# Moving four modulation rows to earlier projection groups, and two loads of the state recurrence to the job that uses them

**Profile.** One profiled execution on the slowest core, in us unless ns is written; L12 is line 12 of the kernel. 1 busy time (PEld: TensorE's weight loads), 2 busy tenths in 40 slices (PEclk: granted clock), 3 DMA queues, 4 the chain that ended last, 5 costly groups with the idle time before them and its releaser, 6 DMA issues.

```text
span 2705.9 us, 48153 instructions
## 1 busy us (share of the span) xinstructions
PE 2600.9 (96%) x20256; PEld 2507.4 (93%) x20256; DVE 1874.8 (69%) x2519; ACT 1115.2 (41%) x1381; POOL 228.6 (8%) x190
## 2 busy tenths in 40 slices
PE   7999989989999999899999999999999999999999
PEld 5799988889999999899999999999899888899999
DVE  7865767676766675679975566654487888897563
ACT  1033545455334334444443344444444444434432
POOL 0000000000000000000466620001100000000000
PEclk9999999999999999999999999999999999999999
DMA  9965546456778886478776776655565554465654
GB/s 406 424 240 156 177 145 208 158 178 199 260 274 278 274 276 215 134 253 275 263 228 214 216 216 182 184 183 180 164 199 174 151 158 135 146 188 172 207 179 133
DMA packets 243462, 568.13 MB, mean 210 GB/s; under 512 B 17424, under 2 KB 21520, under 8 KB 228784
## 3 DMA queue, kind: packets, MB, share of 16 engines
q1 hardware_dynamic: 233776, 530.33, 60.4%
q0 software_dynamic: 9472, 34.74, 3.5%
HBM read 550.85 MB, written 14.16 MB: 209 GB/s over the span
## 4 chain that ended last, share of the span: by engine, by line
PE 80%; DVE 9%; DVEq 3%; DMA 3%; ACT 3%; issue 2%; SPq 0%; POOL 0%; ACTq 0%
PE pair L1798 71%; DVE wlo L1277 3%; DMA wraw<-ada_wT_dram 2%; ACT whi L1272 2%; PE pair L1370 1%; DVE wraw L1253 1%; PE pair L1804 1%; PE pair L1791 1%; DVEq L338 1%; PE bank L499 1%; PE bank L1370 1%; PE states_in L1375 1%; PE states_in L1097 0%; PE states_in L684 0%; DMA ob_f<-lru_scratch 0%
## 5 line engine op out<-in xcount | busy, mean ns | idle before, releaser
L1277 DVE TENSOR_TENSOR wlo<-wraw,whi 128x1024 fp32r<-128x1024 f32 x777 | 979.6, 1267 | 660.7 <-ACT whi L1272 638.7
L1272 ACT ACTIVATE whi<-wraw 128x1024 fp32r<-128x1024 f32 x777 | 819.3, 1059 | 1350.1 <-PE pair L1798 815.4
L1798 PE MATMUL pair<-h_hi,whi 128*128 128x256 f32 x3936 | 1137.3, 289 | 20.7 <-DVE h_lo L426 9.1
L1798 PE MATMUL pair<-h_lo,whi 128*128 128x256 f32 x3936 | 1121.9, 285 | 0.0
L1798 PE MATMUL pair<-h_hi,wlo 128*128 128x256 f32 x3936 | 1121.2, 285 | 0.0
L1798 PEld LDWEIGHTS pair<-h_hi,whi 128*128 128x128 f32 x3936 | 762.7, 194 | 40.4 <-issue 34.5
L1798 PEld LDWEIGHTS pair<-h_lo,whi 128*128 128x128 f32 x3936 | 762.7, 194 | 0.7
L1798 PEld LDWEIGHTS pair<-h_hi,wlo 128*128 128x128 f32 x3936 | 761.7, 194 | 0.0
L1253 DVE SCALAR_TENSOR_TENSOR wraw<-wraw,cb 128x2048 f32<-128x2048 f32 x96 | 221.2, 2306 | 51.1 <-DMA wraw<-ada_wT_dram 50.0
L1798 PE MATMUL pair<-hid_hi,whi 128*128 128x256 f32 x768 | 218.5, 284 | 0.0
L1798 PE MATMUL pair<-hid_hi,wlo 128*128 128x256 f32 x768 | 217.3, 283 | 0.0
(11 more groups left out here) (443 smaller groups left out, 3279.4 us busy)
## 6 DMA issues: line engine op xcount, KB each, us to landing
wraw<-w_in_dram SPq DMA_DIRECT2D x312, 512.0 KB, 3.7
wraw<-ada_wT_dram SPq DMA_DIRECT2D x96, 1024.0 KB, 5.7
wraw<-ffn_up_dram SPq DMA_DIRECT2D x192, 512.0 KB, 3.8
wraw<-ffn_down_dram SPq DMA_DIRECT2D x96, 512.0 KB, 4.6
wraw<-w_out_dram SPq DMA_DIRECT2D x64, 512.0 KB, 4.1
wfour<-w_in_dram SPq DMA_DIRECT2D x16, 1024.0 KB, 13.6
wraw<-proj_a_dram SPq DMA_DIRECT2D x32, 512.0 KB, 5.1
wraw<-proj_b_dram SPq DMA_DIRECT2D x32, 512.0 KB, 4.8
```

The source lines that it names most:

```text
L1272: sc.activation(whi[:, r, 0:w], wraw[:, PLACE[z], 0:w], ACT.Copy).then_inc(hi_ready, 1)
L1277: ve.tensor_tensor(wlo[:, PLACE[z], 0:w], wraw[:, PLACE[z], 0:w], whi[:, r, 0:w].bitcast(F32), ALU.subtract).then_inc(lo_ready, 1)
L1798: ins = te.matmul(pair[:, o, :], w[:, at_w + o * P:at_w + (o + 1) * P], x, start=(k == 0 and o % 2 == 0 and t == 0), stop=(k == last and t ...
```

**Timings so far.**

- median of three runs: 2707.67 us (2705.41 to 2709.2)
- profiled execution, its own time / its span: 2707.67 us / 2705.9 us
- mean granted clock of TensorE: 0.982
- busy TensorE matmul / VectorE / ScalarE / GpSimd: 96% / 69% / 41% / 8%
- share of the chain that ended last: TensorE / VectorE / DMA: 80% / 9% / 3%

**Computes.**

```python
mod = (c_act @ ada_w[l] + ada_b[l])[:, None, :]             # 6 x 2048 values
sh1, sc1, g1, sh2, sc2, g2 = jnp.split(mod, 6, axis=-1)
h = rmsnorm(x, norm1_g[l]) * (1.0 + sc1) + sh1
y = token_mixer(h, ...)       # z = h @ w_in, split into q, k, v, gates, lx, ly, ga, gb; attention, RG-LRU
x = x + g1 * y                # g1: the 16 rows ("columns" 32 to 47 of mod) that the change moves
...
proj = rms_norm(x, w) @ w_in_2                               # second block: q, k, v, a_gate, u, z, g_a, g_s
bu_re = jnp.einsum('blgh,gph->blgp', u, B_re)                # the state inputs: u times B
...                                                          # complex recurrence over the 256 tokens
_, _, s_re, s_im = lax.associative_scan(combine, (a_re, a_im, b_re, b_im), axis=1)
```

**Change tried.** The 16 ada rows 32 to 47 lay behind the second slot of q0 to q3 and of ly0 to ly3 (slot index 1) and behind slots 1 and 3 of lx0 to lx3. Now they lie behind slots 1 and 3 of k1 and v1, and behind slot 1 alone of each q, lx and ly group. And the job `first_turns`, which ran two units after the start of q2(0) in the second block and loaded the first two `bz` and `turns` tiles, is gone; GpSimd issues these four loads at the start of the job `states`, each `turns` ahead of its `bz`.

```diff
-    at = [(out[of("q", i)], 1) for i in range(4)] + [(out[of("ly", i)], 1) for i in range(4)]
-    at += [(out[of("lx", i)], s) for i in range(4) for s in (1, 3)]
+    at = [(out[of(kind, 1)], s) for kind in ("k", "v") for s in (1, 3)]
+    at += [(out[of("q", i)], 1) for i in range(4)] + [(out[of(kind, i)], 1) for i in range(4) for kind in ("lx", "ly")]
     at.sort(key=lambda a: (out.index(a[0]), a[1]))
     for n, (g, s) in enumerate(at):
         g.ada[s] = [32 + n]
...
-    def first_turns(j):
-
+    def states(j):
+
+
+        me, ins = j.me, None
         j.sync("to_pool", "dve", "pool", j.drained())
-        if j.me == "pool":
-            po.wait_ge(pe_units, U1[of("down", 3, 1)])
+        if me == "pool":
             po.wait_ge(turns_out, 256)
             for n in range(2):
+                load_turns(n)
                 load_bz(n)
-                load_turns(n)
-        yield
-
-    def states(j):
-
-
-        me, ins = j.me, None
         if me == "dve":
             j.eng.wait_ge(spilled, 16)
...
-    job(first_turns, start_of("q2", 0) + 2)
     job(states, start_of("ag2", 0) + 1, end_of("gs2", 3) - 2)
```

**Predicted.** TensorE was taken to set the pace nearly everywhere (96% busy), idling in lx and ly behind VectorE's ada rows. Savings of 11.5 us less costs of 2 and 5.5 gave 2703.5 us, likeliest 2703 us, range 2696 to 2710.

**Outcome.** Change in run time: +0.55%.

| | before | after |
|---|---|---|
| median | 2708.18 us (2705.41 to 2709.2) | 2722.2 us (2721.07 to 2725.24) |
| ratio, with 95% interval | | 1.0055 (1.0038 to 1.0073) |
| span of the profiled execution | 2705.9 us | 2720.5 us |
| mean granted clock of TensorE | 0.982 | 0.979 |

What follows compares the result with a forecast made beforehand.

Steps and rivals of the forecast that it cites:

- An ada row less in each lx group, and an earlier load in ly, save 10 us, and 1.5 more by the clock.: First projection: lx waits shrink 8 us, ly's by up to 2.67, together 10; granted clock gives 1 to 2 us back.
- Rows at k1 and v1 delay TensorE by about 2 us.: First compression: blocks end at 166.55 us, TensorE starts at 166.97, so two or three added rows cost about 2 us.
- Idle time costs some clock: Shorter lx and ly idling returns 1 to 2 us of clock; the late bz stall grows from 4.5 to about 5.5.
- A late bz (the tile of the first state inputs) stalls TensorE 4.5 us, 5.5 with the clock.: State inputs: request near 2046.4 us, bz second, 0.5 us later, landing 4.3 us after issue; 4.5 us stall, about 5.5 with clock.
- The sum.: Whole kernel: -11.5 + 2 + 5.5 = -4, or 2703.5 us; likeliest 2703 us with a little more from the clock.
- The strongest way to the other side: VectorE behind in k1 and v1, TensorE waits 6 us; lx saves half, bz costs 7: 2714 us; chance of slower 0.11.

**Why the prediction was wrong.**

The forecast was 2703 us, 0.2% faster, with a range up to 2710; the kernel became 14 us slower, 2722.2 us. The main cause: four ada rows placed at k1 and v1 hold two places each in the ring of ten, so that the weight tiles behind them are asked for only as TensorE frees places. The ninth tile from the start of k1 left at 149.05 us instead of 138.47 and took 12.3 us to land, with the DMA engines full. VectorE, which must split it before it makes the "blocks" that a compression step of TensorE needs, ended the blocks 8.6 us later; TensorE waited 8.3 us for them and had half its clock for 20 us from within that wait on. Up to q1 this costs 21.6 us in the trace, against 12.6 that the q, lx and ly groups give back; two late loads in the second block cost 9.2 more.

- *An ada row less in each lx group, and an earlier load in ly, save 10 us, and 1.5 more by the clock.* Right in direction and in the sum of 11.5, for the trace gives back 12.6 us; but the sum came out partly by luck. Between 273 and 694 us TensorE's idle time fell by 8.1 us, less than 10 (its wait for the softmax step behind a row from 8.2 to 2.9), and the same matmuls took 4.4 us less at a granted clock of 0.98 instead of 0.96, more than the 1 to 2 us that were put down without a working. With the four rows left out altogether the kernel was 13.6 us faster (ratio 0.9955, 0.9938 to 0.9972).
- *Rows at k1 and v1 delay TensorE by about 2 us.* This step failed: 21.6 us. It looked at the rows' time on VectorE and at the 0.42 us between the last block and the matmul that takes it; two or three rows of 2.3 us make more than 2 us against that already, and the forecast gave no working for the difference. VectorE's time was the smaller part all the same: with the rows moved alone, TensorE was 18.7 us later in q0 than at the end of k1, against the kernel before, and with VectorE's work on them cut to 1/32 this lag was still 16.5 us. What the step did not count was the ring. A row takes two places of ten, so the ninth tile had to wait for three units of TensorE and left 10.6 us later. With the rows' bytes cut as well, but their places kept, the lag was still 9.7 us; without the rows there was none (-0.1). With the rows moved further back, where the DMA engines were 29% busy and a row landed in 5.01 us, a row that was asked for late because the ring was full made TensorE wait 11.2 us.
- *Idle time costs some clock* was put at 1 us for the late bz and at nothing for k1 and v1. That failed as well. In the stretch from 160 to 200 us the mean granted clock is 0.74 instead of 0.98: of its two levels, 2.4 and 1.2 GHz, TensorE has the lower one for 20 us from within the wait of 8.3 us on, through all 64 matmuls of the compression (13.91 us instead of 7.09). That is 6.8 us, and the matmuls from there into q0 lose another 4.7. The Trainium skill, "TensorE: Matmul & The Clock Gate", section "HAM oscillation — how this bites in real kernels", tells of matmuls that start cold again after each wait for a load. This trace agrees: the compression behind the wait of 8.3 us ran at half clock from its first matmul on.
- *A late bz (the tile of the first state inputs) stalls TensorE 4.5 us, 5.5 with the clock.* The mechanism was right, the size too small: request at 2056.96 us, landing 5.24 us later instead of 4.3, a wait of 5.8 us, and 3.3 us at a lower clock behind it. The 4.3 us were the median of loads that took from 3.0 to 5.3; the one issued nearest in time in the kernel before, at 2072.4 us, took 5.2. Moving these loads alone cost 8.2 us (ratio 1.0034, 1.0024 to 1.0044).
- *The sum.* -11.5 + 2 + 5.5 was forecast; measured in the trace are -12.6 + 21.6 + 9.2, plus 1.5 in between, less 4.4 that later slack takes up (which was not in the sum) and less 0.8 by which that execution was ahead at the end of k1: 14.5. The strongest way to the other side that was named, VectorE falling behind in k1 and v1, was the right place, but was priced at 6 us.

What stays open: no run took the places away and kept the bytes, so what the places cost by themselves, with everything else as in the change, is not shown. With the places alone kept, the lag of 9.7 us is a wait of 1.3 us and 8.4 us of slower matmuls behind it: 4.8 in the compression (11.87 against 7.09 us), 3.6 from there into q0. Why so short a wait went with so much clock is not shown either.

**What to carry to other kernels.**

Before work is moved along a streamed list, look not only at which engine is idle there but at the buffers: how many places the moved item holds, and from which unit on the loads behind it wait for a release. A ring that runs ahead of its consumer is itself slack; an item that takes two places of ten spends it, and where a load takes long to land (12 us here) that costs more than the item's own time on VectorE did here. Price a wait of TensorE by what runs behind it: here a wait of 8.3 us ahead of small matmuls cost 6.8 us more in them and 4.7 in the matmuls behind.

**What the runs showed of the hardware.**

After a wait of TensorE of only 1.3 us, by the profile, ahead of the compression matmuls (loads and VectorE work cut), these still took 11.87 us instead of 7.09, at a mean granted clock of 0.62 from 167 to 180 us; in the kernel before, where TensorE went into them from full work, the granted clock stayed at 1.00 through them. But the clock also fell without any wait: in the kernel before, while TensorE ran the 96 matmuls of the gates (48 columns each) back to back, the mean granted clock was 0.65:

```profile
193.46:209.31 15.85, 15.85 (x98) 15.85 (x97) 11.63 (x47) 1.16 (x2) 0.00 (x0) 0.65 0.13 41
```

So how much of the fall belongs to the wait and how much to the small matmuls behind it is not taken apart. The software-queued load of 128 KB that TensorE waited for, issued 0.56 us behind one of 512 KB, landed 5.24 us after its issue; the eight such loads of the kernel before took 3.0 to 5.3 us, median 4.3, so that its place behind the larger load is not shown to be the reason.
